# Stick-breaking queries and keys by one level of Strassen's scheme

## The edit

The 8 groups of queries and keys become 4 units of two groups each. A unit splits weights, channels and tokens in two (even and odd blocks of `HN`, left and right 256 tokens) and makes 7 products of 4 matmuls each, 28 matmuls of 256 columns, in three half banks u, v and c. VectorE makes the sums of the input (d1 to d4) once in each layer, GpSimd the sums of the weights for each unit. ScalarE copies u out four times and v once while products are still added to them, and VectorE joins the pieces in place. Unit 0 is made around the latents' norm; units 1 to 3 and then the unchanged value groups stand in the heads' loop, with `BESIDE` of 9 steps a round (a step is two half-width matmuls, or one full). Each wait on a count of `sp_kept` is for a copy, of `sp_joined` for a join. The index helpers, semaphores and counts of groups change with it.

```diff
...
+        SP_UNITS = MH
+        SP_BANKS = ((2, 3, 0), (2, 3, 0), (1, 2, 3), (0, 1, 2))
+        SP_PIECES = [VSB[:, 0, :], VSB[:, 1, :], VSB[:, 2, :], VSB[:, 3, :], CPAD[:, 0:S], CPAD[:, S:2 * S], ar(20992, S), BC[:, 0:S]]
+        SP_D = [[p.rearrange("p (j s) -> p j s", s=HALF_S) for p in SP_PIECES[2 * i:2 * i + 2]] for i in range(4)]
+        SP_SUMS = [GW[:, :, :].rearrange("p k n -> p (k n)"), HBT[:, 3, :], RSTD[:, :]]
+        SP_KEPT = DECAYS[:, 0:HALF_S]
...
+        def sp_made_at(L, n, i):
+            return NT + sp(L, 7, n, i)
...
+        def sp_regions(n):
+            return [PS[i][:, LEFT] for i in SP_BANKS[n]]
+        def sp_weights(n):
+            return quarters(slot(LB + (13, 15)[n // 2]), 256 * (n % 2), 256 * (n % 2) + P)
+        def sp_weight_sums(n):
+            return summed_weights(SP_SUMS, sp_weights(n))
+        def sp_outputs(n):
+            dst, m = (QSB, KSB)[n // 2], 2 * (n % 2)
+            bias = [SMB[:, m + i:m + i + 1] if n < 2 else vec("b_ksb", m + i) for i in range(2)]
+            return [dst[:, m + i, :] for i in range(2)], bias, SB_SCALE if n < 2 else 1.0
+        def sp_pool(pool, L):
+            for n in range(SP_UNITS):
+                if n % 2 == 0:
+                    arrived(pool, LB + (13, 15)[n // 2], (L, L_BLOCKS))
+                a, (s1, s2, s3, s4) = sp_weights(n), sp_weight_sums(n)
+                if n == 0:
+                    pool.wait_ge(hn_ready, L * 16 + 4 * KC)
+                else:
+                    pool.wait_ge(sp_made, sp_made_at(L, n - 1, 2))
+                pool.tensor_tensor(s1, a[1][0], a[1][1], ALU.add).then_inc(sp_wsum, 1)
+                pool.wait_ge(sp_wsum, sp_wsum_at(L, n, 1))
+                if n > 0:
+                    pool.wait_ge(sp_made, sp_made_at(L, n - 1, 3))
+                pool.tensor_tensor(s2, s1, a[0][0], ALU.subtract).then_inc(sp_wsum, 1)
+                pool.tensor_tensor(s3, a[0][0], a[1][0], ALU.subtract).then_inc(sp_wsum, 1)
+                pool.wait_ge(sp_wsum, sp_wsum_at(L, n, 2))
+                if n > 0:
+                    pool.wait_ge(sp_made, sp_made_at(L, n - 1, 6))
+                pool.tensor_tensor(s4, a[0][1], s2, ALU.subtract).then_inc(sp_wsum, 1)
+        def sp_input_dve(dve, L):
+            d1, d2, d3, d4 = SP_D
+            base = KC + L * 8
+            dve.wait_ge(hn_ready, L * 16 + 4 * KC)
+            for hf in range(2):
+                even, odd = HN[:, 4 * hf:4 * hf + 4:2, :], HN[:, 4 * hf + 1:4 * hf + 4:2, :]
+                dve.tensor_tensor(d1[hf], even[:, :, RIGHT], even[:, :, LEFT], ALU.subtract).then_inc(sp_xsum, 1)
+                dve.tensor_tensor(d3[hf], odd[:, :, RIGHT], even[:, :, RIGHT], ALU.subtract).then_inc(sp_xsum, 1)
+                dve.wait_ge(sp_xsum, base + 4 * hf + 2)
+                dve.tensor_tensor(d2[hf], d3[hf], even[:, :, LEFT], ALU.add).then_inc(sp_xsum, 1)
+                dve.wait_ge(sp_xsum, base + 4 * hf + 3)
+                dve.tensor_tensor(d4[hf], odd[:, :, LEFT], d2[hf], ALU.subtract).then_inc(sp_xsum, 1)
+        def sp_unit_steps(pe, L, n):
+            even, odd = HN[:, 0::2, :], HN[:, 1::2, :]
+            d1, d2, d3, d4 = SP_D
+            u, v, c = sp_regions(n)
+            a = sp_weights(n)
+            s1, s2, s3, s4 = sp_weight_sums(n)
+            def product(o, w, moving, fresh):
+                for j in range(KC // 2):
+                    x = moving[j // 2][:, j % 2, :] if isinstance(moving, list) else moving[:, j, :]
+                    if n == 0 and isinstance(moving, list):
+                        pe.wait_ge(sp_xsum, KC + L * 8 + 4 * (j // 2) + 4)
+                    mm = pe.matmul(o, w[:, j, :], x, start=(fresh and j == 0), stop=(j == KC // 2 - 1), skip_group_check=True)
+                    if j == KC // 2 - 1:
+                        mm.then_inc(sp_made, 1)
+                    if j % 2 == 1:
+                        yield j
+            if n % 2 == 0:
+                arrived(pe, LB + (13, 15)[n // 2], (L, L_BLOCKS))
+            free = {0: LG + GL["lat"] + 3, 1: LG + GL["vm"] + 1}
+            if n in free:
+                pe.wait_ge(proj_taken, L * L_GROUPS + free[n])
+            elif n == 2:
+                pe.wait_ge(proj_taken, L * L_GROUPS + (LG + GL["value"]))
+            else:
+                pe.wait_ge(sp_joined, sp_joined_at(L, 1, 1))
+            yield from product(u, a[0][0], even[:, :, LEFT], True)
+            if n in free:
+                pe.wait_ge(proj_taken, L * L_GROUPS + (free[n] + 1))
+            else:
+                pe.wait_ge(sp_kept, sp_kept_at(L, n - 1, 5))
+            pe.wait_ge(sp_wsum, sp_wsum_at(L, n, 1))
+            yield from product(v, s1, d1, True)
+            pe.wait_ge(sp_wsum, sp_wsum_at(L, n, 2))
+            pe.wait_ge(sp_kept, sp_kept_at(L, n, 1))
+            yield from product(u, s2, d2, False)
+            if n == 1:
+                pe.wait_ge(proj_taken, L * L_GROUPS + (LG + GL["vm"] + 3))
+            elif n > 1:
+                pe.wait_ge(sp_joined, sp_joined_at(L, n - 1, 3))
+            yield from product(c, a[0][1], odd[:, :, LEFT], True)
+            pe.wait_ge(sp_wsum, sp_wsum_at(L, n, 3))
+            pe.wait_ge(sp_kept, sp_kept_at(L, n, 3))
+            yield from product(u, s3, d3, False)
+            pe.wait_ge(sp_wsum, sp_wsum_at(L, n, 4))
+            pe.wait_ge(sp_kept, sp_kept_at(L, n, 2))
+            yield from product(v, s4, odd[:, :, RIGHT], False)
+            pe.wait_ge(sp_kept, sp_kept_at(L, n, 4))
+            yield from product(u, a[1][1], d4, False)
         def sb_proj_steps(pe, L):
-            it, gi = (L, L_BLOCKS), (L, L_GROUPS)
-            for i in range(12):
-                m, n = i % 4, LB + (13, 15, 16)[i // 4]
-                if m == 0:
-                    arrived(pe, n, it)
-                if i < 8:
-                    yield from group_steps(pe, LG + sbg(i), gi, channel_products(slot(n), m, HN))
+            for n in range(1, SP_UNITS):
+                yield from sp_unit_steps(pe, L, n)
+            arrived(pe, LB + 16, (L, L_BLOCKS))
+            for t in range(NT):
+                if t in (0, 3):
+                    pe.wait_ge(sp_joined, sp_joined_at(L, SP_UNITS - 1, 1 if t == 0 else 3))
+                elif t == 2:
+                    pe.wait_ge(sp_kept, sp_kept_at(L, SP_UNITS - 1, 5))
+                yield from group_steps(pe, LG + GL["value"] + t, (L, L_GROUPS), token_products(slot(LB + 16), t, HN))
+        SP_AT = (1, 2, 3, 5, 7)
+        SP_JOIN_AT = (4, 5, 6)
+        SP_STEPS = 14 * (SP_UNITS - 1)
+        def sp_copies_act(act, L, n, copies):
+            u, v, c = sp_regions(n)
+            (out0, out1), bias, scale = sp_outputs(n)
+            for i in copies:
+                act.wait_ge(sp_made, sp_made_at(L, n, SP_AT[i]))
+                if i == 0:
+                    act.activation(out0[:, LEFT], u, ACT.Identity, scale=scale, bias=bias[0]).then_inc(sp_kept, 1)
+                elif i == 1:
+                    if n > 0:
+                        act.wait_ge(sp_joined, sp_joined_at(L, n - 1, 2))
+                    act.activation(SP_KEPT, v, ACT.Copy, scale=scale).then_inc(sp_kept, 1)
+                elif i == 2:
+                    act.activation(out0[:, RIGHT], u, ACT.Identity, scale=scale, bias=bias[0]).then_inc(sp_kept, 1)
+                elif i == 3:
+                    act.activation(out1[:, RIGHT], u, ACT.Identity, scale=scale, bias=bias[1]).then_inc(sp_kept, 1)
                 else:
-                    yield from group_steps(pe, LG + sbg(i), gi, token_products(slot(n), m, HN))
-        def sb_taken_by(matmuls):
-            return sum(KC * (i + 1) <= matmuls + KC for i in range(12))
-        def sb_proj_act(act, L, i):
-            b = take(act, LG + sbg(i), (L, L_GROUPS))
-            m = i % 4
-            if i < 4:
-                act.activation(QSB[:, m, :], b[:, :], ACT.Identity, scale=SB_SCALE, bias=SMB[:, m:m + 1]).then_inc(proj_taken, 1)
-            elif i < 8:
-                act.activation(KSB[:, m, :], b[:, :], ACT.Identity, bias=vec("b_ksb", m)).then_inc(proj_taken, 1)
-            else:
-                act.activation(VSB[:, m, :], b[:, :], ACT.Copy).then_inc(proj_taken, 1)
+                    act.activation(out1[:, LEFT], u, ACT.Identity, scale=scale, bias=bias[1]).then_inc(sp_kept, 1)
+        def sp_join_dve(dve, L, n, joins):
+            u, v, c = sp_regions(n)
+            (out0, out1), bias, scale = sp_outputs(n)
+            for i in joins:
+                dve.wait_ge(sp_made, sp_made_at(L, n, SP_JOIN_AT[i]))
+                if i == 0:
+                    dve.wait_ge(sp_kept, sp_kept_at(L, n, 1))
+                    dve.scalar_tensor_tensor(out0[:, LEFT], c, scale, out0[:, LEFT], ALU.mult, ALU.add).then_inc(sp_joined, 1)
+                elif i == 1:
+                    dve.wait_ge(sp_kept, sp_kept_at(L, n, 4))
+                    dve.tensor_tensor(out1[:, RIGHT], out1[:, RIGHT], SP_KEPT, ALU.add).then_inc(sp_joined, 1)
+                else:
```

(76 more changed lines are left out.)

## What the kernel has to compute

```python
h = rms_norm(x, g_norm1[l]) * (1.0 + sc1) + sh1
u = h @ w_in[l] + b_in[l]
q_lat, kv_lat, k_rope, q_sb, k_sb, v_sb, gate_mla, gate_sb = jnp.split(u, IN_SPLIT_POINTS, axis=-1)
# q_sb, k_sb, v_sb: 512 columns each; the latents: 256 + 128 + 64; the gates: 1024 each
q = (rms_norm(q_lat, g_q_lat[l]) @ w_uq[l]).reshape(b, s, MLA_HEADS, QK_HEAD_DIM)
kv = (rms_norm(kv_lat, g_kv_lat[l]) @ w_ukv[l]).reshape(b, s, MLA_HEADS, QK_NOPE_DIM + V_HEAD_DIM)
q = rms_norm(q, g_q_head[l]); k = rms_norm(k, g_k_head[l])       # the heads' steps, then rope
y_mla = causal_softmax_attention(q, k, v_mla)
y_sb = stick_breaking_attention(q_sb, k_sb, v_sb)                # each as 4 heads of 128
```

## Where the time went without the edit

| | us |
|---|---|
| median of 3 runs | 2791.38 |
| range | 2789.28 to 2800.14 |
| the profiled execution's own time | 2787.57 |
| its span | 2785.7 |
| TensorE busy in the span | 2659.8 (95%) |
| VectorE, ScalarE, GpSimd busy | 1407.3, 658.5, 692.2 |
| share of the chain of waits on TensorE | 81% |

### Its profile

The page is one execution under the profiler, slowest core; times in us unless marked ns, Lnnn a source line. Parts: engine busy times, 40 slices in busy tenths (PEclk is TensorE's granted clock), DMA queues, the critical chain, the costliest instruction groups (busy, mean ns, idle before and its releaser), DMA issues.

```text
span 2785.7 us, 29823 instructions
## 1 busy us (share of the span) xinstructions
PE 2659.8 (95%) x12011; PEld 1677.8 (60%) x12011; DVE 1407.3 (51%) x2188; ACT 658.5 (24%) x1353; POOL 692.2 (25%) x584
## 2 busy tenths in 40 slices
PE   6999989999979998899999999999999999999998
PEld 3445538443443333444558788888445568788887
DVE  4546683799721111333325777752234235777741
ACT  2233453111211111223223222210213232222201
POOL 1000004321022333000006255444000016344361
PEclk9999999999989999999999999999999999999999
DMA  7221031799569996311112122222221022222220
GB/s 267 76 91 46 1 119 35 264 365 370 185 273 392 379 373 245 126 61 61 61 61 91 61 91 91 72 83 70 83 91 61 31 84 69 90 91 91 71 94 33
DMA packets 175782, 369.04 MB, mean 132 GB/s; under 512 B 16852, under 2 KB 101490, under 8 KB 162166
## 3 DMA queue, kind: packets, MB, share of 16 engines
q1 hardware_dynamic: 140672, 274.74, 27.8%
q0 software_dynamic: 33360, 87.91, 8.7%
q10 hardware_dynamic: 1613, 4.47, 0.4%
HBM read 407.55 MB, written 16.81 MB: 152 GB/s over the span
## 4 chain that ended last, share of the span: by engine, by line
PE 81%; DVE 11%; DMA 4%; issue 2%; ACT 2%; ACTq 0%; POOL 0%; DVEq 0%; SPq 0%; POOLq 0%
PE PSALL L2819 28%; PE PSALL L609 22%; PE PSALL L3076 6%; PE PSALL L2093 6%; DVE AR L405 3%; PE PSALL L2116 3%; PE PSALL L1545 1%; PE PSALL L1031 1%; DMA AR<-in_w_ada 1%; PE PSALL L2868 1%; PE PSALL L625 1%; PE PSALL L550 1%; PE PSALL L2082 1%; PE PSALL L634 1%; DMA AR<-in_w_up 1%
## 5 line engine op out<-in xcount | busy, mean ns | idle before, releaser
L609 PE MATMUL PSALL<-HN,W 128*128 128x512 f32 x1296 | 576.2, 595 | 5.7 <-ACT CPAD L989 5.7
L609 PEld LDWEIGHTS PSALL<-HN,W 128*128 128x128 f32 x1296 | 241.1, 190 | 302.3 <-issue 296.3
L2819 PE MATMUL PSALL<-AR,W 128*128 128x256 f32 x1376 | 313.8, 379 | 1.1 <-ACT SQ L2898 1.1
L2819 PEld LDWEIGHTS PSALL<-AR,W 128*128 128x128 f32 x1376 | 261.3, 190 | 37.3 <-issue 1.9
L2779 POOL TENSOR_TENSOR AR<-W 128x512 f32<-128x512 f32 (+1 forms) x46 | 50.6, 1101 | 843.9 <-DMA W<-in_w_branch_sb 485.7
L2819 PE MATMUL PSALL<-HN,W 128*128 128x256 f32 x672 | 158.7, 379 | 0.0
L609 PE MATMUL PSALL<-W,HN 128*128 128x512 f32 x320 | 143.4, 599 | 1.6 <-DVE W L1502 1.6
L2819 PEld LDWEIGHTS PSALL<-HN,W 128*128 128x128 f32 x672 | 127.7, 190 | 18.2 <-issue 1.0
L405 DVE SCALAR_TENSOR_TENSOR AR<-AR,CACT 128x512 f32<-128x512 f32 x161 | 121.0, 752 | 10.0 <-DMA AR<-in_w_ada 2.0
L2784 POOL TENSOR_TENSOR W<-W 128x512 f32<-128x512 f32 (+2 forms) x74 | 124.5, 1683 | 0.0
L2819 PE MATMUL PSALL<-AR 128*128 128x256 f32 x528 | 119.1, 379 | 0.0
(11 more groups left out here) (610 smaller groups left out, 4182.5 us busy)
## 6 DMA issues: line engine op xcount, KB each, us to landing
W<-in_w_up SPq DMA_DIRECT2D x60, 1024.0 KB
AR<-in_w_ada POOLq DMA_DIRECT2D x48, 1024.0 KB, 8.5
W<-in_w_in SPq DMA_DIRECT2D x22, 2048.0 KB
W<-in_w_down SPq DMA_DIRECT2D x16, 1408.0 KB
W<-in_w_gate SPq DMA_DIRECT2D x16, 1024.0 KB
W<-in_w_down SPq DMA_DIRECT2D x16, 1024.0 KB
AR<-in_w_gate SPq DMA_DIRECT2D x16, 1024.0 KB
AR<-in_w_up SPq DMA_DIRECT2D x16, 1024.0 KB
```

Source lines behind the costliest of these rows:

```text
L609: mm = pe.matmul(o, l, r, start=(i == 0), stop=(i == len(products) - 1))
L2819: mm = pe.matmul(o, w[:, j, :], moving[:, j, :], start=(fresh and j == 0), stop=(j == n - 1), skip_group_check=True)
```

## Expected

TensorE was taken to set the pace. Removed products (3.3 us) and filled waits (2.4) made 5.7 us per layer; new waits returned 3.3, leaving 2.4, about 5 over both layers: 2786.5 us, between 2779.5 and 2793.5.

## Timing with the edit

| | before | after |
|---|---|---|
| median of 8 runs, us | 2791.06 | 2771.6 |
| range, us | 2783.69 to 2800.14 | 2767.34 to 2782.01 |
| span of the profiled execution, us | 2785.7 | 2769.9 |

What follows compares the result with a forecast made beforehand.

Steps and rivals of the forecast that it cites:

- the size of the removed work: Query and key matmuls: 27.5 us per layer become 24.2 us as half-width products, removing 3.3 us per layer.
- The fillers on the waits: Matmuls moved ahead of latents' sums, heads' first sum and first scores fill idle time: about 1.2 plus 1.2 us per layer.
- The new waits: TensorE waits for ScalarE's copies in unit 0, before the heads' projections and in their loop: about 3.3 us per layer.
- The way to end slower: Heads' loop: copies, joins and norms interlock, TensorE waits 1 us more in six rounds and for late values; about 2797 us.
- VectorE's joins and GpSimd's sums: Joins of the pieces and sums of the weights beside TensorE's products: claimed to just fit; no size given.

## Afterwards

### Why the prediction was wrong

The direction was right, the size was not: 5 us were forecast, about 17 were measured, and the time of 2771.6 us lies below the forecast range. The measure behind the time is the stretch of each layer that the change touches, from the first matmul of the latents' paired group to the first of the stick-breaking scores.

The main cause of the measured 17 us is the matmul work that seven products in place of eight take off TensorE, 6.6 us per layer, in a stretch where TensorE has hardly a gap. With the products alone put into the kernel, all fillers left where they had been, the stretch fell from 123.20 to 117.46 us in each layer and the kernel took 0.9947 of the time before. With an eighth product put back into the changed kernel the stretch grew by 6.91 us and the ratio went from 0.9938 to 0.9985.

**The step that failed: the size of the removed work.** The prediction read 24 records of 512 columns in 10.30 us, 0.429 us each, and charged each of the 64 query and key matmuls of a layer with one record: 27.5 us before, 24.2 after, 3.3 us saved per layer. But in these float32 kernels every matmul of the program is two records. The 24 records that it read are one round of the heads' loop, in which the program has 12 matmuls. The groups of TensorE in the kernel before, from 1160 to 1292 us, show it again; the columns are line, operation, count, busy us, mean ns, idle before:

```profile
L609 PE MATMUL PSALL<-HN,W 128*128 128x512 f32 x140 | 61.7, 592 | 0.0
...
L2595 PE MATMUL PSALL<-AR,MK 128*128 128x512 f32 x16 | 8.3, 599 | 0.6 <-DVE AR L2616 0.6
...
L2590 PE MATMUL PSALL<-AR,MK 128*128 128x512 f32 x6 | 3.1, 592 | 0.0
```

The loop has 8 rounds with one sum of squares each (L2595), and 16 records; it has 3 rotations (L2590), and 6 records. So a full matmul costs 0.858 us and a half-width one 0.432. Queries and keys were 128 records, 54.93 us (at 24 in 10.30 us), and became 224 half records, 48.37 us (at 32 in 6.91 us): 6.6 us saved per layer, twice the forecast. The total count says the same: 2 layers x 48 more matmuls x 2 records are the 192 by which the page's count grew. The Trainium skill, "FP8 and Floating Point Precision", section "TensorE Precision Notes", says that true FP32 takes 4 passes through the array. The trace shows two records to a matmul and no single pass, so no run here shows the four.

**The fillers on the waits** were forecast at 2.4 us per layer, from 2.60 us of idle time in the trace. With the fillers alone moved in the kernel before (two query matmuls ahead of the latents' sums, two ahead of the heads' loop, two of the gates ahead of the first scores) the stretch lost 3.10 us per layer. The mechanism held. The idle times left out two things. They count from a modelled end that lies later than the pace of the records: in that run the row of four records ahead of the heads' loop lasts 1.88 us, and the next row starts 1.71 us after it (1202.83 to 1204.54). And the row behind a wait is longer: the heads' first sum lasts 1.13 us behind its wait and 1.02 without it.

**The new waits** were forecast at 3.3 us per layer, in four places. One came as forecast: TensorE waits for the last copy of the first unit of queries ahead of the heads' projections, 0.77 us from start to start (1188.00 plus four records of 0.216, to 1189.63), against an estimate of 0.8 for which the prediction shows no working (the trace before has a like wait of 0.78 us, for ScalarE ahead of the last of the latents' sums). The trace marks this wait "issue"; the copy stands in it:

```profile
1189.06 0.47 ACT L2493 ACTIVATE AR<-PSALL,SM 128x256 f32<-128x256 f32 x1 [2.98 <-PE PSALL L2423]
```

The other three were to come from ScalarE's copies, queued behind a Ln and Exp: 0.5 us in the first unit, 1.2 and 0.8 in the heads' loop. In the loop TensorE was to want the copy two steps later. A step is two half-width matmuls or one full; at one record to a matmul two steps last 0.86 us, and they last 1.73. ScalarE in the changed kernel, first round of the loop:

```profile
1210.01 0.69 ACT L2723 ACTIVATE TMP<-PSALL,EPSC 128x512 f32<-128x512 f32 x1 [1.99 <-PE PSALL L2747]
1210.73 0.63 ACT L2724 ACTIVATE TMP<-TMP 128x512 f32<-128x512 f32 x1
1211.27 0.46 ACT L2483 ACTIVATE AR<-PSALL,SM 128x256 f32<-128x256 f32 x1
```

The copy does stand behind both, but TensorE's product in between lasts 1.73 us (eight records), and TensorE starts the next one 0.33 us late (2.06 us from start to start; the trace marks 0.17 us as idle) instead of 1.2. The other two waits did not appear at all. That the three were sized with the same wrong unit is inferred, as the prediction does not show their working; the sizes fit it, since 0.86 us more of matmuls leaves 0.34 of the 1.2 us and nothing of the 0.8 and 0.5.

**The sum, put right**, per layer: 6.6 from the products and 3.1 from the fillers, less 0.77 for the one round trip and 0.33 for the late copy, is 8.6; measured are 8.43. Every miss went the same way: the gain was taken as half of what it was, the fillers as somewhat less and the new waits as three times as long, so nothing cancelled. The outcome that came, faster by over 0.5%, had been given a chance of 0.03.

**The way to end slower** (copies, joins and norms locking into each other, and the values' weights coming late) did not happen: in the trace after, the first value matmul starts 0.87 us after the start of the last product's last four records, which is their own time. VectorE's joins and GpSimd's sums stayed off TensorE's path, as forecast: no wait of TensorE in the stretch ends on either of them.

### What to carry to other kernels

Before a row's duration is multiplied by a count from the program, divide the trace's count by the program's, on a line whose loop count is known: the factor of two here halved a forecast gain, and probably made three forecast waits too long as well. Where an engine runs almost without gaps, as TensorE does in this stretch, work taken away or added can show in full (6.91 us for 32 added records). Measure a wait from start to start, against the pace of the records around it: the idle times alone gave 2.60 us where 3.10 were to be had.

### What the runs showed of the hardware

VectorE and GpSimd held each other up where an operation of VectorE with two SBUF inputs ran beside a GpSimd sum. The timeline of the changed kernel at two places:

```profile
1211.85 1.42 POOL L2386 TENSOR_TENSOR GW<-W 128x512 f32<-128x512 f32 x1 [23.13 <-PE PSALL L2423]
...
1212.06 1.75 DVE L2789 SCALAR_TENSOR_TENSOR AR<-AR,VEC,TMP 64x512 f32<-64x512 f32 x1
```
```profile
1234.68 1.65 POOL L2395 TENSOR_TENSOR RSTD<-W,HBT 128x512 f32<-128x512 f32 x1 [4.40 <-PE PSALL L2423]
...
1235.23 1.64 DVE L2775 TENSOR_TENSOR AR<-AR 128x512 f32<-128x512 f32 x1
```

L2789 has a median of 0.751 us and took 1.75; L2775 has 0.692 and took 1.64. Both ended 0.54 us behind the GpSimd operation's end, as if they had waited for it. The GpSimd sums were longer too, 1.42 and 1.65 us against 1.26 and 1.27 at their shortest; a VectorE operation with two SBUF inputs was under way when each began (L2787 from 1211.39, L2774 from 1234.50). A VectorE operation with one of its inputs in PSUM ran beside a GpSimd sum at its usual 0.69 us, and the sum took 1.27:

```profile
1215.20 1.27 POOL L2391 TENSOR_TENSOR W<-W 128x512 f32<-128x512 f32 x1
...
1215.59 0.69 DVE L2773 TENSOR_TENSOR AR<-PSALL,HBT 128x512 f32<-128x512 f32 x1 [1.78 <-PE PSALL L2740]
```

The Trainium skill, "SBUF — State Buffer", section "SBUF: two separate sides", says that the port pair which VectorE and GpSimd share is an exclusive lock, taken also by a VectorE operation with two SBUF inputs against a GpSimd operation that reads SBUF, and held for the whole instruction. These rows agree with it; no wait of TensorE followed from them.
